# Weighted outputs added in DRAM by accumulating scatters instead of a combine stage, in a mixture-of-experts kernel

### What is the reference?

```python
weights = g_w * top_p / jnp.sum(top_p, axis=-1, keepdims=True)
expert = g_idx[:, None] * EXPERTS_PER_GROUP + top_j
...
def expert_block(args):
    e, xb = args                       # xb: up to 128 token rows x 1024, one expert
    h = jax.nn.silu(xb @ w_gate[e]) * (xb @ w_up[e])     # 1024 -> 512
    return h @ w_down[e]                                 # 512 -> 1024

ys = lax.map(expert_block, (blk_eid, xs)).reshape(P, D)
ys = ys * slot_w[:, None]
out = jnp.zeros((N + 1, D), ys.dtype).at[slot_tok].add(ys)[:N]
...
h = h + hierarchical_moe(rms_norm(h, norm2_g[l]), ...)
```

### Which lines change?

1. Slots are laid out in whole blocks of 128 for each expert, so block b begins at slot 128 b. A slot holds two words, the token's number and its weight; unused slots hold a spare row number (1024 and up, another for each partition) and weight 0.
2. `residual` also stores each finished 128 rows of x2 to a DRAM array `acc`; `route` zeroes spare rows of `acc` and `xn`, and fills the slots ahead of the scatters.
3. In `experts`, x, y and slot numbers have two buffers each. The slot numbers of block b+2 are loaded during step b, and the gather of x for block b+1 waits for the transpose of block b-1 instead of that of block b. The slots are loaded a second time for the output.
4. ScalarE scales y by the slot's weight as it leaves PSUM, and GpSimd adds it to `acc` by an indirect DMA that accumulates. Each is waited for before the next.
5. The high parts of the last block's down weights go to the gate's buffers, so their split no longer stands behind the last but one down product.
6. The combine stage is gone; one DMA copies the 4 MB of `acc` to the output in DRAM.

```diff
 # residual, SyncE queue
+                if t >= 1:
+                    sp.wait_ge(x2_done, 2 * t)
+                    sp.dma_start(io["acc"][(t - 1) * P:t * P, :], x2[:, t - 1, :]).then_inc(acc_stored, 16)
 # scatter_tokens
             pool.indirect_dma_start(io["tokens"], bass.IndirectOffsetOnAxis(ap=dest[:, c, t:t + 1], axis=0),
-                                    ids[:, t:t + 1], None).then_inc(scattered, 16)
+                                    pay[:, c, t, :], None).then_inc(scattered, 16)
 # experts, SyncE queue
             pairs = walk(sp, step)
-            load(DOWN, 2 * pairs - 1, 1)
+            gate(sp, stored, 32 * pairs, passed)
+            rows = "(r k) d -> r (k d)"
+            sp.dma_start(io["out"][0].rearrange(rows, k=4), io["acc"][0:SEQ].rearrange(rows, k=4)).then_inc(acc_out, 16)
+            sp.wait_ge(acc_out, 16)
 # experts, GpSimd
-            def load_x(b):
-                first = entry(pool, b, 1, SLOTS)
-                if not early(b, 1):
-                    gate(pool, x_turned, b, pool_passed)
-                pool.dma_start(slot_token[:], io["tokens"][bass.ds(first, P), :]).then_inc(token_in, 16)
-                pool.wait_ge(token_in, 16 * b + 16)
+            def load_tokens(b, par):
+                pool.dma_start(slot_in[par][:], slots(b)).then_inc(token_in, 16)
+
+            def load_x(b, par):
+                if not early(b, 2):
+                    gate(pool, x_turned, b - 1, pool_passed)
+                gate(pool, token_in, 16 * b + 16, pool_passed)
                 move_rows(pool, b, lambda n: pool.indirect_dma_start(
...
-            def store_y(b):
-                row = entry(pool, b, 1, SLOTS)
+            def load_out(b, par):
+                pool.dma_start(slot_out[par][:], slots(b)).then_inc(out_in[par], 16)
+
+            def add_y(b, par):
                 gate(pool, y_done, b + 1, pool_passed)
-                move_rows(pool, b, lambda n: pool.dma_start(io["ys"][bass.ds(row, n), :], y_sb[0:n, :])
-                          .then_inc(stored, 16))
+                move_rows(pool, b, lambda n: pool.indirect_dma_start(
+                    io["acc"], bass.IndirectOffsetOnAxis(ap=slot_out[par][0:n, 0:1], axis=0),
+                    y_sb[par][0:n, :], None, compute_op=ALU.add).then_inc(stored, 16))
                 pool.wait_ge(stored, 16 * b + 16)
                 pool.sem_inc(y_free, 1)
...
-                if not last:
-                    load_x(b + 1)
+                if left:
+                    load_x(b + 1, 1 - par)
+                if left > 1:
+                    load_tokens(b + 2, par)
                 if not early(b, 2):
-                    store_y(b - 2)
+                    add_y(b - 2, par)
+                if not early(b, 1):
+                    load_out(b - 1, 1 - par)
 # experts, ScalarE
+            def split_last(s, b, i):
+                act.wait_ge(raw_in[1][2 * DOWN + s], 16 * i + 16)
+                act.wait_ge((half_done, product_done)[s][GATE], b + 1)
+                act.activation(w_hi[s][:], raw[1][2 * DOWN + s][:], ACT.Copy).then_inc(whi, 1)
...
-                act.activation(y_sb[:], p_y[:], ACT.Copy).then_inc(y_done, 1)
+                act.activation(y_sb[par][:], p_y[:], ACT.Copy,
+                               scale=slot_out[par][:, 1:2].bitcast(F32)).then_inc(y_done, 1)
...
             pairs = walk(act, step)
-            y_out(2 * pairs - 2)
-            for s in range(2):
-                split(DOWN, s, 2 * pairs - 1, 1, pairs - 1)
             h_split(2 * pairs - 1)
-            y_out(2 * pairs - 1)
+            y_out(2 * pairs - 2, 0, pairs)
+            y_out(2 * pairs - 1, 1, pairs)
 # program
-        with ExitStack() as c:
-            combine(nc, mem, sem, c, io, dest, weights, x2)
```

More of the change, by code:

```diff
@@ L1327, in _, with scatter_tokens @@
             score(NB - 1)
-def scatter_tokens(pool, io, dest, ids, blocks, scattered):
+def scatter_tokens(pool, io, dest, pay, blocks, scattered):
     for t in blocks:
@@ L1335, in scatter_tokens, with route @@
             pool.indirect_dma_start(io["tokens"], bass.IndirectOffsetOnAxis(ap=dest[:, c, t:t + 1], axis=0),
-                                    ids[:, t:t + 1], None).then_inc(scattered, 16)
-def route(nc, mem, sem, ctx, io, logits, dest, weights, table, ids, scattered):
+                                    pay[:, c, t, :], None).then_inc(scattered, 16)
+def route(nc, mem, sem, ctx, io, logits, dest, pay, table, scattered, acc_stored):
     W = 2 ** 100
@@ L1356, in route @@
     iot4, iotj, iot8, iotp = (tile("iot4", NB, NG, dtype=I32), tile("iotj", NE, dtype=I32),
-                              tile("iot8", NB, NE, dtype=I32), tile("iotp", 1, dtype=I32))
+                              tile("iot8", NE, NB, dtype=I32), tile("iotp", 1, dtype=I32))
     gmax, gsum, gsel = tile("gmax", NB), tile("gsum", NB), tile("gsel", NB)
     d4, e4, oh4, c4 = (tile(n, NB, NG) for n in ("d4", "e4", "oh4", "c4"))
-    lem, lem2, d32, c32, oh1, oh2, both = (tile(n, NB, NE) for n in ("lem", "lem2", "d32", "c32", "oh1", "oh2", "both"))
+    lem, lem2, d32, c32, oh1, oh2 = (tile(n, NB, NE) for n in ("lem", "lem2", "d32", "c32", "oh1", "oh2"))
+    both = tile("both", NE, NB)
     m1, m2, dm, em, sel, w1 = (tile(n, NB) for n in ("m1", "m2", "dm", "em", "sel", "w1"))
-    tot, pos, hit = tile("tot", NB, NE), tile("pos", NB, NE), tile("hit", NB, NE)
-    pre = tile("pre", NB + 1, NE)
-    inc, start, nblk, bend, bst, lo, ind, rowv = (tile(n, NE) for n in ("inc", "start", "nblk", "bend", "bst", "lo", "ind", "rowv"))
+    upto, pos, hit, hit8 = tile("upto", NE, NB), tile("pos", NE, NB), tile("hit", NB, NE), tile("hit8", NE, NB)
+    nblk, bend, bst, bst128, lo, ind, rowv = (tile(n, NE) for n in ("nblk", "bend", "bst", "bst128", "lo", "ind", "rowv"))
     destf, tabf, tabi = tile("destf", 2, NB), tile("tabf", 4), tile("tabi", 4, dtype=I32)
-    zero = tile("zero", 1, dtype=I32)
+    spare, zero_row = tile("spare", P, 2, dtype=I32), tile("zero_row", D)
+    weights = pay[:].bitcast(F32)[:, :, :, 1]
     ones = io["onesp"]
@@ L1373, in route @@
      tab_stored, tab_in, zeroed) = (sem("rt_" + n) for n in names)
+    spares = sem("rt_spares")
     lg, le = logits[:, :, 0:NG], logits[:, :, NG:NG + NE]
@@ L1382, in _ @@
         def _(sp):
-            sp.wait_ge(iotas, 7)
-            sp.dma_start(io["tokens"][SLOTS:XROWS, :], zero[:]).then_inc(zeroed, 16)
+            sp.wait_ge(spares, 3)
+            sp.dma_start(io["tokens"].rearrange("(b p) c -> b p c", p=P), spare[0:MAXBLK + 1]).then_inc(zeroed, 16)
+            sp.dma_start(io["xn"][SEQ:SEQ + P, :], zero_row[:]).then_inc(zeroed, 16)
+            sp.dma_start(io["acc"][SEQ:SEQ + P, :], zero_row[:]).then_inc(zeroed, 16)
             sp.wait_ge(tab_done, 1)
@@ L1389, in _ @@
             sp.wait_ge(tab_in, 16)
-            sp.wait_ge(zeroed, 16)
+            sp.wait_ge(acc_stored, 16 * NB)
         @block.gpsimd
@@ L1396, in _ @@
             pool.iota(iotj[:], pattern=[[1, NE]], base=0, channel_multiplier=0).then_inc(iotas, 1)
-            pool.iota(iot8[:], pattern=[[P, NB], [0, NE]], base=0, channel_multiplier=0).then_inc(iotas, 1)
+            pool.iota(iot8[:], pattern=[[0, NE], [P, NB]], base=0, channel_multiplier=0).then_inc(iotas, 1)
             pool.iota(iotp[:], pattern=[[0, 1]], base=0, channel_multiplier=1).then_inc(iotas, 1)
-            pool.memset(zero[:], 0).then_inc(iotas, 1)
-            pool.iota(ids[:], pattern=[[P, NB]], base=0, channel_multiplier=1)
+            pool.memset(fresh[:], 1.0).then_inc(consts, 1)
+            pool.wait_ge(consts, 1)
+            pool.memset(fresh[:, :, 0:1], 0.0).then_inc(iotas, 1)
             pool.memset(before[:], 1.0).then_inc(consts, 1)
-            pool.wait_ge(consts, 1)
+            pool.wait_ge(consts, 2)
             pool.affine_select(out=before[:], in_=before[:], compare_op=ALU.is_gt, fill=0.0, base=0,
                                pattern=[[1, P]], channel_multiplier=-1).then_inc(iotas, 1)
+            pool.memset(spare[:, :, 1:2], 0).then_inc(spares, 1)
+            pool.iota(spare[:, :, 0:1].rearrange("p j o -> p (j o)"), pattern=[[1, P]], base=SEQ,
+                      channel_multiplier=0).then_inc(spares, 1)
+            pool.memset(zero_row[:], 0.0).then_inc(spares, 1)
+            for c in range(2):
+                pool.iota(pay[:, c, :, 0:1].rearrange("p t o -> p (t o)"), pattern=[[P, NB]], base=0,
+                          channel_multiplier=1).then_inc(spares, 1)
+            pool.wait_ge(spares, 5)
+            pool.wait_ge(zeroed, 48)
             pool.wait_ge(dest_done, 1)
-            scatter_tokens(pool, io, dest, ids, range(NB // 2), scattered)
+            scatter_tokens(pool, io, dest, pay, range(NB // 2), scattered)
         @block.scalar
@@ L1456, in _ @@
             dve.tensor_tensor(dm[:], m2[:], m1[:], ALU.subtract).then_inc(dm_done, 1)
-            dve.tensor_tensor(both[:], oh1[:], oh2[:], ALU.add).then_inc(both_done, 1)
```

(157 more changed lines are left out.)

34 lines of the change are left out of this document (17 added, 17 removed).

### What did one profiled run look like?

How to read it: one execution, slowest core, us unless ns; L and a number is a source line. 1 busy time by engine, 2 the same in 40 slices (tenths; PEclk the granted TensorE clock), 3 DMA queues, 4 the chain that set the end, 5 groups by cost and what they waited for, 6 DMA issues and landing times. The chain is left out here.

```text
span 2289.9 us, 27022 instructions
## 1 busy us (share of the span) xinstructions
PE 2057.3 (90%) x9580; PEld 1634.7 (71%) x9580; DVE 1099.9 (48%) x1192; ACT 879.5 (38%) x1021; POOL 153.6 (7%) x210
## 2 busy tenths in 40 slices
PE   3999999999989999999999897991699999999980
PEld 3888887888868877766666586871578777877760
DVE  4313132111124442056666534334588888888863
ACT  4111111222223333234444412111467776777750
POOL 0000000000000000000000000003111111111103
PEclk9999999999999999989999998985799999999995
DMA  5552422644316545122233144212899999999945
GB/s 122 53 47 37 46 37 37 83 81 73 92 55 147 148 112 140 41 73 72 70 86 86 27 148 149 74 55 74 324 342 371 367 365 349 387 369 371 371 160 224
DMA packets 132992, 358.77 MB, mean 157 GB/s; under 512 B 16113, under 2 KB 74482, under 8 KB 108354
## 3 DMA queue, kind: packets, MB, share of 16 engines
q1 hardware_dynamic: 114242, 296.17, 43.4%
q0 software_dynamic: 18688, 61.78, 8.7%
HBM read 309.92 MB, written 47.99 MB: 156 GB/s over the span
## 5 line engine op out<-in xcount | busy, mean ns | idle before, releaser
L1713 DVE TENSOR_TENSOR ex_wlo<-ex_raw,ex_whi 128x2048 fp32r<-128x2048 f32 x192 | 430.9, 2284 | 108.1 <-ACT ex_whi L1659 108.1
L1659 ACT ACTIVATE ex_whi<-ex_raw 128x2048 fp32r<-128x2048 f32 x192 | 363.4, 1913 | 42.0 <-DMA ex_raw<-in_w_exp_gate_dram 29.2
L323 PE MATMUL cm_o<-h_hi,cm_wlo 128*128 128x512 f32 x640 | 213.0, 414 | 4.2 <-DVE c_lo L493 4.2
L323 PE MATMUL cm_o<-h_lo,cm_whi 128*128 128x512 f32 x640 | 211.4, 411 | 0.0
L323 PE MATMUL cm_o<-h_hi,cm_whi 128*128 128x512 f32 x640 | 211.1, 411 | 0.0
L1054 PE MATMUL at_o<-at_pt,vx 128*128 128x512 f32 (+4 forms) x448 | 179.5, 482 | 0.0
L776 PE MATMUL qk_mm<-qk_wlo,h_hi 128*128 128x512 f32 (+1 forms) x416 | 167.6, 403 | 9.0 <-DVE qk_wlo L659 9.0
L889 ACT ACTIVATE at_pt<-at_st 128x512 f32<-128x512 f32 (+4 forms) x224 | 101.1, 451 | 188.3 <-PE at_st L1040 147.4
L313 DVE TENSOR_TENSOR cm_wlo<-cm_raw,cm_whi 128x1024 fp32r<-128x1024 f32 x48 | 58.7, 1223 | 238.1 <-ACT cm_whi L309 237.1
L777 PE MATMUL qk_mm<-qk_whi,h_lo 128*128 128x512 f32 (+1 forms) x416 | 165.5, 398 | 0.0
L778 PE MATMUL qk_mm<-qk_whi,h_hi 128*128 128x512 f32 (+1 forms) x416 | 164.2, 395 | 0.0
(11 more groups left out here) (291 smaller groups left out, 3834.1 us busy)
## 6 DMA issues: line engine op xcount, KB each, us to landing
ex_raw<-in_w_exp_gate_dram SPq DMA_DIRECT2D x64, 1024.0 KB, 8.6
ex_raw<-in_w_exp_up_dram SPq DMA_DIRECT2D x64, 1024.0 KB, 7.3
ex_raw<-in_w_exp_down_dram SPq DMA_DIRECT2D x64, 1024.0 KB, 7.5
cm_raw<-in_w_in_dram SPq DMA_DIRECT2D x40, 512.0 KB, 8.5
qk_raw<-in_w_in_dram SPq DMA_DIRECT2D x12, 1024.0 KB, 7.8
at_ka<-ka_scratch SPq DMA_DIRECT2D x32, 260.0 KB
qa_scratch<-qk_t POOLq DMA_DIRECT2D x8, 1024.0 KB, 13.7
at_qa<-qa_scratch SPq DMA_DIRECT2D x16, 512.0 KB
```

The source lines that it names most:

```text
L323: last = pe.matmul(out, w[s][:, k, :], y[:, k, c], start=(k == 0 and step == 0), stop=(k == KT - 1 and step == 2))
L1659: act.activation(w_hi[2 * unit + s][:], raw[par][2 * unit + s][:], ACT.Copy).then_inc(whi, 1)
L1713: dve.tensor_tensor(w_lo[par][2 * unit + s][:], raw[par][2 * unit + s][:], f32(w_hi[2 * unit + s][:]), ALU.subtract).then_inc(wlo, 1)
```

### How fast was the old version?

| | us |
|---|---|
| median of 3 runs | 2295.52 (2291.84 to 2298.25) |
| profiled execution, its own time | 2291.35 |
| span of its trace | 2289.9 |
| granted TensorE clock, mean of the span | 0.951 |
| PE busy | 2057.3 (90%) |
| PE weight loads busy | 1634.7 (71%) |
| DVE busy | 1099.9 (48%) |
| ACT busy | 879.5 (38%) |
| POOL busy | 153.6 (7%) |
| bytes moved | 358.77 MB |

### Did it help?

Change in run time: -3.1%.

The changed kernel takes 2224.76 us (median of 4 runs, 2220.84 to 2226.68), the kernel before 2293.89 us beside it (2291.84 to 2298.25). The ratio is 0.9694, with a 95% interval of 0.9673 to 0.9715: 69 us less in the medians, 65.7 us less in the two traces (spans 2289.9 and 2224.2 us).

A forecast was written before the change was run, and what follows sets the result against it. The prediction took TensorE and the DMA engines as both close to full in the expert stage. It summed 32 us at the end and 13 us in the loop to 45 us, forecasting 2250 us, range 2230 to 2269.

The forecast's parts named there:

- The loop's term: Expert loop: x gathered a block earlier removes less than half of 31 us of waits, 13 us.
- what the waits for x were worth: Expert stage: PE's gaps end on gathered x rows, 75.3 us, 44.3 us at the stage's start; up to 31 us can go.
- what full DMA engines would take back: Expert loop: accumulating scatters read 0.3 MB more a block, plus a second slot load, on full DMA engines; 13 of 31 us remain.
- The end: After the loop: earlier weight split, one scatter and a copy replace the combine stage; 28 to 40 us gained, 32 taken.
- this product would stay at full clock: Last down product: only the split of h, about 2.5 us, precedes it; full clock, y out near 2231 us.
- The last scatter: At the end, after y leaves PSUM: one accumulating scatter, about 6 us by estimate.
- The copy of 4.2 MB: At the very end: 12 us at the combine stage's 360 GB/s, 23 us at half that rate.
- The way to the other side: Expert loop: accumulating scatters slow the weight stream 1.7 us a block, 54 us over 32 blocks; about 2317 us; slower had chance 0.06.

### Why was the prediction wrong?

The forecast was 2250 us, with 2230 to 2269 as its range; measured were 2224.76 us. The direction and both places of the gain were right. The loop's term was far too small: 13 us were forecast and 33.6 us came.

**The main cause.** The 65.7 us of the traces are 33.6 us in the loop over the expert blocks and 36.7 us at the end, less 4.6 us at the start. The loop is counted from the first transposes of x to the last transposes of h. What held it was the load of slot numbers in line in GpSimd's stream: between the landing of y's store and the gather of x. GpSimd took 19.0 us from one store to the next on average, and TensorE needs 17.6 us for a block when it has no gaps; 1.4 us a block over 31 blocks is 43 us. Moved a block ahead alone, in the kernel before, it took the loop from 609.3 to 566.9 us and the kernel from 2290.38 to 2249.29 us. Put back in line in the changed kernel, it took the loop to 648.0 us and the kernel to 2297.74 us: without this part the change gains nothing. The same chain is then longer, 20.4 us a turn, with 1.0 us more for the issue of the second slot load and 0.8 us more for the accumulating scatter.

**The step that failed: what the waits for x were worth.** The prediction read 75.3 us of waits on the matmul row of the transposes, took 44.3 us off for the start of the stage, and called the remaining 31 us the most that could go. It put them down to x gathered a block earlier, which takes a second x buffer, and did not price GpSimd's chain. The slot load moved alone, with one x buffer, gave 42.4 us. The matmul row was the wrong one: its ends are modelled, a product reads 0.39 us long while the next one starts 0.23 us after it, and part of every gap vanishes behind that end. The row of the weight loads of the same transposes has them; in the waits of the kernel before, from 1612 to 2222 us (total, times, longest):

```profile
PEld ex_pxT L1776 <- DMA ex_x<-xn_scratch,ex_slot_token: 85.8, 24, 45.0
PE ex_pxT L1776 <- DMA ex_x<-xn_scratch,ex_slot_token: 75.3, 21, 44.3
```

85.8 - 45.0 = 40.8 us. The remaining 1.6 us can be the clock, which read 0.93 and 0.97 in two stretches with such gaps and 1.00 from 1650 to 2150 us once they were gone; that part is argued from the rows and not shown. Three windows of the kernel before (busy PE, PEld, DVE, ACT, POOL, then granted clock, DMA share, GB/s):

```profile
1700.00:1750.00 50.00, 45.71 (x207) 37.55 (x206) 39.25 (x24) 35.12 (x26) 7.94 (x9) 0.93 0.91 341
1750.00:1900.00 150.00, 141.35 (x665) 115.79 (x664) 124.81 (x72) 109.60 (x80) 16.42 (x23) 1.00 0.98 365
1900.00:1950.00 50.00, 46.25 (x209) 37.76 (x209) 37.21 (x22) 33.23 (x24) 7.58 (x8) 0.97 0.96 346
```

The Trainium skill, Perfetto Trace Analysis, section "Identifying the Most-Contended Engine", says that matmul busy time is no good measure of how close a kernel is to its limit and that the busy share of the weight loads is one. By that rule, the trace agrees: from 1750 to 1900 us of the kernel before the weight loads were busy 115.79 of 150 us, 77%, against 83% where there were no gaps, so 7% of the time was lost; the matmuls read 94%, which looks like 6%.

**The second step that failed: what full DMA engines would take back.** The prediction took a share of 1.01 at 386 GB/s as nearly full, and let the accumulating scatters and the second slot load eat 18 of 31 us. With the slot load moved alone the same engines moved 395 to 401 GB/s at a share of 1.02. A share near 1 stood here beside anything from 367 to 401 GB/s, so it does not say that no more fits. The Trainium skill, DMA: Bandwidth & Descriptors, section "Where 436 GB/s comes from", puts the ceiling of the ports at 435.2 GB/s; the most that a window of 100 us showed here is 401. The cost itself is real and half of what was charged: with scatters that write instead of add, the loop is 567.3 us, with the addition 575.7 us, and with half the weight bytes beside the addition 567.1 us. So the loop's account is 42.4 us won and 8.8 us given back, against 31 and 18 in the forecast.

**The end: the mechanism was right, the size a little small.** 32 us were forecast out of 28 to 40, 36.7 us came. The forecast's terms, y out at 2231 us, 6 us for the scatter and 12 to 23 us for the copy, add up to 2249 to 2260 us, not to 2250 to 2262. The last down product, which waited for its weights' split behind the product before it, was expected 2.5 us after the last transposes of h, and started 2.5 us after them. That this product would stay at full clock did not hold: for 3 us its matmuls started 0.43 us apart instead of 0.23 us, and y left PSUM 10.6 us after the transposes instead of the 9.8 us forecast. With that split late again y leaves PSUM 6.9 us later and the kernel takes 2232.97 us. The rest, 30.2 us, is the time from y leaving PSUM to the end, 51.6 us with the combine stage and 21.4 us with one scatter and the copy. The last scatter was forecast at 6 us, and the copy was issued 6.1 us after y left PSUM. The copy of 4.2 MB, for which 12 to 23 us were allowed, landed 14.9 us after its issue; the 32 us taken left it about 21 us, and that is where the forecast of the end was too small. No run put the combine stage back; the 30.2 us are read from the two traces.

**The start: no effect was forecast.** The first transposes came 4.6 us later in the changed kernel. Four other kernels with the same stages ahead of the loop had them at 1611.6, 1612.0, 1617.3 and 1619.9 us, so no cause can be named for it.

**The way to the other side** was that the accumulating scatters slow the weight loads by 1.7 us a block. The loop did get slower by the addition, by 8.4 us over 31 steps, 0.3 us a block.

### What carries over to other kernels?

On an engine that issues transfers in order and waits for one before it issues the next, add up the landings that it waits for around one turn of its loop, busy or not, and compare the turn with the time that the busiest engine needs: GpSimd was busy 13% of the loop (78.02 of 608 us), and its turn of 19.0 us held a PE that needs 17.6 us and read 94% busy. Moving a 0.5 KB load out of that chain was worth 42 us here, and the output change is only a gain together with it. To price PE's gaps, take the idle time of the weight loads, not that of the matmuls; and don't take a DMA share of 1.0 for a lack of room, look for a wait that ends on the transfer that you would speed up.

### What did the runs show of the hardware?

- An accumulating scatter of 64 to 96 rows of 4 KB is dearer than a plain one in three rows, with the same bytes: its instruction on GpSimd has a median of 1.95 us against 0.95 us, it lands after a median of 8.6 us against 7.1 us, and the software queue takes 14.2% of the engines' time against 9.9%. With half the weight bytes beside it the accumulating one took a median of 1.50 us on GpSimd and landed after 6.5 us, so part of both times comes from the other traffic.
- The time of a weight load from issue to landing grew from about 8 us to 23 us while the loop became shorter. Nearly all of that time was hidden behind other work: between 1650 and 2150 us ScalarE waited 101.7 us in all for weight loads, and the loop is 8.6 us longer than with half the weight bytes. In the run with the plain scatter it was 15 us, and ScalarE waited 4.1 us.
